# Order of wide and narrow weight products in the gate/up and down tiles of a feed-forward layer

### What is the reference?

```python
def swiglu(h, w_gate, w_up, w_down):
    return (jax.nn.silu(h @ w_gate) * (h @ w_up)) @ w_down

# in each of 4 layers i
x = x + g1 * y
h = modulate(rms_norm_2(x, norm_gain[i, 1]), sh2, sc2)
x = x + g2 * swiglu(h, ffn_w_gate[i], ffn_w_up[i], ffn_w_down[i])
```

### What was edited?

In a gate/up step the four tiles are taken two by two: the wide products of both tiles, then the narrow products of both. In the first seven down steps the wide products of all 22 channel tiles come first and then all narrow ones. There tile_done is now told after the wide products of a piece, so that ScalarE may overwrite the high part; since VectorE may still read that high part, ScalarE waits for w_lo of the step before as well. The eighth down step has the order it had. The number of matmuls, casts and subtractions is unchanged.

```diff
--- before.py
+++ after.py
@@ -693,7 +693,7 @@
 
             def high_product(dst, w, x, start):
 
-                mm(dst[:, :], w, both(*x), start=start, stop=False)
+                return mm(dst[:, :], w, both(*x), start=start, stop=False)
 
             def low_product(dst, w, x, stop):
 
@@ -1369,16 +1369,17 @@
 
                     def gate_up(step):
                         n = n0 + step
-                        for f in range(4):
-
-                            pe.wait_ge(gu_sum, 4 * (GU * i + step - 1) + f + 1)
-                            pe.wait_ge(w_hi, 4 * split_count(i, step) + f + 1)
-                            for k in range(KT):
-                                high_product(bank[f], gu_hi(step, f)[:, k, :], (part["xsq"][:, k, :], part["hT"][:, k, :]), k == 0)
-                            pe.wait_ge(w_lo, 4 * split_count(i, step) + f + 1)
-                            for k in range(KT):
-                                m = low_product(bank[f], part["w_gu"](n, f)[:, k, :], (part["xsq"][:, k, :], part["hT"][:, k, :]), k == KT - 1)
-                            m.then_inc(tile_done if f < 3 else used[n % RING], 1)
+                        for two in ((0, 1), (2, 3)):
+                            for f in two:
+                                pe.wait_ge(gu_sum, 4 * (GU * i + step - 1) + f + 1)
+                                pe.wait_ge(w_hi, 4 * split_count(i, step) + f + 1)
+                                for k in range(KT):
+                                    high_product(bank[f], gu_hi(step, f)[:, k, :], (part["xsq"][:, k, :], part["hT"][:, k, :]), k == 0)
+                            for f in two:
+                                pe.wait_ge(w_lo, 4 * split_count(i, step) + f + 1)
+                                for k in range(KT):
+                                    m = low_product(bank[f], part["w_gu"](n, f)[:, k, :], (part["xsq"][:, k, :], part["hT"][:, k, :]), k == KT - 1)
+                                m.then_inc(tile_done if f < 3 else used[n % RING], 1)
 
                     def first_w(f, k):
 
@@ -1425,28 +1426,34 @@
 
                             pe.wait_ge(x_done, KT * (3 + 2 * i) + step - (RING - 1) + RING * r)
                         b = bank[5 + step % RING]
-                        for f in range(4):
-                            def operands(k):
-
-                                at = (k - parts[f]) * P
-                                return (part["whd"][f][:, at:at + P], part["w_down"](n, f)[:, at:at + P],
-                                        (part["hid_hi"][k // 2][:, k % 2, :], part["hid"][:, k, :]))
-
-                            if step < KT - 1:
+
+                        def operands(f, k):
+
+                            at = (k - parts[f]) * P
+                            return (part["whd"][f][:, at:at + P], part["w_down"](n, f)[:, at:at + P],
+                                    (part["hid_hi"][k // 2][:, k % 2, :], part["hid"][:, k, :]))
+
+                        if step < KT - 1:
+                            for f in range(4):
                                 pe.wait_ge(w_hi, 4 * split_count(i, step, True) + f + 1 + 4 * RING * r)
                                 for k in range(parts[f], parts[f + 1]):
                                     if step == 0:
                                         pe.wait_ge(f_lo, GU * i + k // 2 + 1)
-                                    hi, lo, x = operands(k)
-                                    high_product(b, hi, x, k == 0)
+                                    hi, lo, x = operands(f, k)
+                                    m = high_product(b, hi, x, k == 0)
+                                if f < 3:
+                                    m.then_inc(tile_done, 1)
+                        for f in range(4):
                             pe.wait_ge(w_lo, 4 * split_count(i, step, True) + f + 1 + 4 * RING * r)
                             for k in range(parts[f], parts[f + 1]):
-                                hi, lo, x = operands(k)
+                                hi, lo, x = operands(f, k)
                                 if step < KT - 1:
                                     m = low_product(b, lo, x, k == FT - 1)
                                 else:
                                     m = split_product(b[:, 0:T], (hi, lo), x, k == 0, k == FT - 1)
-                            m.then_inc(tile_done if f < 3 else used[n % RING], 1)
+                            if step == KT - 1 and f < 3:
+                                m.then_inc(tile_done, 1)
+                        m.then_inc(used[n % RING], 1)
 
                     for step in range(KT):
                         down(step, 0)
@@ -1941,6 +1948,8 @@
                         wait_used(act, n0 - 1)
                     elif f < 3:
                         act.wait_ge(tile_done, 3 * split_count(i, step - 1, down) + f + 1 + 3 * RING * r)
+                        if down:
+                            act.wait_ge(w_lo, 4 * split_count(i, step - 1, True) + f + 1 + 4 * RING * r)
                     else:
                         wait_used(act, n - 1, r)
                     if not down and step == 2 and f < 2:
```

### What does the profiler show before the change?

One profiled execution on the slowest core, in us unless ns is written; L12 is line 12 of the kernel. 1 busy time (PEld: TensorE's weight loads), 2 busy tenths in 40 slices (PEclk: granted clock), 3 DMA queues, 4 the chain that ended last, 5 costly groups with the idle time before them and its releaser, 6 DMA issues.

```text
span 1964.3 us, 32850 instructions
## 1 busy us (share of the span) xinstructions
PE 1757.6 (89%) x13662; PEld 1431.1 (73%) x13662; DVE 1185.9 (60%) x2062; ACT 855.7 (44%) x1531; POOL 56.6 (3%) x96
## 2 busy tenths in 40 slices
PE   6999867767767899999999899998999999999998
PEld 4898534434434588888888788887688888988887
DVE  1885201101101487888868888884788886787664
ACT  2565100000000367655445565544565544766552
POOL 0200000000000001000000000000000000000000
PEclk9999989989989899999999999999999999999999
DMA  9788999999999964787763377683178776324533
GB/s 402 286 287 321 403 429 429 427 429 429 429 428 428 410 251 173 284 314 272 270 251 129 112 293 290 255 312 148 60 279 320 269 272 242 134 100 171 206 139 122
DMA packets 42627, 550.31 MB, mean 280 GB/s; under 512 B 5520, under 2 KB 5904, under 8 KB 8080
## 3 DMA queue, kind: packets, MB, share of 16 engines
q1 hardware_dynamic: 34992, 452.13, 58.0%
q0 software_dynamic: 7520, 96.56, 13.0%
HBM read 547.53 MB, written 1.05 MB: 279 GB/s over the span
## 4 chain that ended last, share of the span: by engine, by line
PE 64%; DMA 22%; DVE 10%; ACT 3%; issue 1%; SPq 0%; ACTq 0%; DVEq 0%
PE bank L696 23%; PE bank L686 15%; PE bank L700 12%; DMA ring<-in_moe 10%; DMA ada_ring<-in_moe_side 9%; PE bank L1010 2%; PE bank L671 2%; DVE ring_parts L2472 1%; DMA ring<-in_v 1%; DMA ada_ring<-in_ada_last 1%; DVE ring_parts L2724 1%; PE bank L782 1%; PE bank L1292 1%; PE bank L1163 1%; PE bank L1148 1%
## 5 line engine op out<-in xcount | busy, mean ns | idle before, releaser
L700 PEld LDWEIGHTS bank<-acts,ring_parts 128*128 128x128 f32 x2120 | 298.8, 190 | 23.0
L700 PE MATMUL bank<-acts,ring_parts 128*128 128x256 f32 x2120 | 314.5, 282 | 0.0
L696 PE MATMUL bank<-acts,mixT_parts 128*128 128x512 f32 x1032 | 262.6, 394 | 8.1 <-DVE acts L2786 8.1
L696 PEld LDWEIGHTS bank<-acts,mixT_parts 128*128 128x128 f32 x1032 | 184.3, 189 | 44.6 <-DVE acts L2786 12.8
L2403 DVE TENSOR_TENSOR mixT<-mixT,bank 128x128 f32<-128x128 f32 x32 | 9.2, 288 | 339.4 <-ACT mixT L1671 339.4
L686 PE MATMUL bank<-acts,ring_parts 128*128 128x256 f32 x728 | 204.9, 281 | 0.0
L1462 ACT CAST mixT_parts<-ring 128x1024 fp32r<-128x1024 f32 (+1 forms) x144 | 143.3, 1000 | 80.2 <-PE bank L700 78.3
L696 PE MATMUL bank<-acts,xn_parts 128*128 128x512 f32 x640 | 160.3, 392 | 0.0
L686 PEld LDWEIGHTS bank<-acts,ring_parts 128*128 128x128 f32 x728 | 138.0, 190 | 0.0
L696 PEld LDWEIGHTS bank<-acts,xn_parts 128*128 128x128 f32 x640 | 115.1, 189 | 20.6
L2300 DVE CUSTOM_DVE_ANT_0 ada_ring<-ada_ring,c_row 128x1024 f32<-128x1024 f32 x108 | 127.2, 1220 | 0.0
(11 more groups left out here) (433 smaller groups left out, 3321.1 us busy)
## 6 DMA issues: line engine op xcount, KB each, us to landing
ring<-in_moe SPq DMA_DIRECT2D x48, 2048.0 KB, 27.2
ada_ring<-in_moe_side SPq DMA_DIRECT2D x48, 2048.0 KB, 25.9
ada_ring<-in_ada POOLq DMA_DIRECT2D x45, 2048.0 KB, 10.2
ring<-in_gu SPq DMA_DIRECT2D x44, 2048.0 KB, 9.0
ring<-in_down SPq DMA_DIRECT2D x32, 1408.0 KB, 6.1
ring<-in_qk SPq DMA_DIRECT2D x12, 2048.0 KB, 8.5
ring<-in_out SPq DMA_DIRECT2D x9, 2048.0 KB, 8.1
ring<-in_na SPq DMA_DIRECT2D x8, 2048.0 KB, 9.2
```

Source lines behind the costliest of these rows:

```text
L696: mm(dst[:, :], w, both(*x), start=start, stop=False)
L700: return mm(dst[:, 0:T], w, x[0], start=False, stop=stop)
```

### How fast was the old version?

| | before |
|---|---|
| median of three runs | 1966.45 us |
| the profiled execution's own time | 1966.52 us |
| its span in the profile | 1964.3 us |
| TensorE matmuls busy | 1757.6 us (89%) |
| VectorE busy | 1185.9 us (60%) |
| ScalarE busy | 855.7 us (44%) |
| TensorE on the chain that ended last | 64% of the span |
| high_product's matmuls (L696) idle until the split of hidden activations (L2786) | 9.5 us in 12 waits, the longest 1.7 us |
| matmul clock granted | 0.972 of full speed on average |

### Faster or slower?

New time over old: 1.0089, so slower.

The changed kernel took 1982.70 us in the median of four runs (1981.55 to 1984.54), against 1965.72 us of the kernel before in four runs on the same chip (1963.29 to 1967.11): the ratio is 1.0089, with a 95% interval of 1.0071 to 1.0106. It is slower by 17.0 us. The profiled execution took 1984.54 us, with a span of 1982.3 us, 18.0 us more than before.

A forecast was written before the change was run, and what follows sets the result against it. The prediction took TensorE to bound the feed-forward layers. At the seam, 1.3 us and 1.8 us made 3.1 us per layer, 12.4 us in four layers; it forecast 1978.5 us, range 1970 to 1985 us.

The forecast's parts named there:

- The regrouping itself gains nothing on TensorE: Steady gate/up steps: TensorE gains nothing, since narrow products take 0.119 us each in a row and between wide ones alike.
- Tile 2 of the last gate/up step ends later, and the hidden activations 1.3 us later: Last gate/up step: tile 2 ends 1.84 us later, so ScalarE copies tile 3's half, and hidden activations follow, 1.3 us late.
- 22 narrow products instead of 4 stand behind the last split, 1.8 us: First down step: two wide and 22 narrow products behind the last split make 3.1 us, 1.8 us more than before.
- 3.1 us per layer, 12.4 us in all, nothing gives it back: Between last gate/up and first down step: 3.1 us lost per layer, 12.4 us in four layers, none recovered behind it.
- The strongest way to the other side: the 9.5 us of waits for the splits disappear: Feed-forward splits not delayed, 9.5 us of wide products' waits hidden under regrouped work: 1957 us; chance 0.06 of over 0.2% faster.

### Why was the prediction right, and where its sum was short?

The main cause of the measured 17.0 us is the seam between the last gate/up step and the first down step of each of the four layers. With only this last gate/up step and the first down step put back into their old order, and all else of the change kept, the kernel took 1965.91 us, a ratio of 0.9994 to the kernel before, where the whole change has 1.0089. At full clock the seam is 3.15 us longer: the hidden activations come 1.2 us later, and 22 narrow products instead of 4 stand behind the last of them (1.96 us).

**"The regrouping itself gains nothing on TensorE": right, but for a little.** The argument was that a narrow product takes 0.119 us in a run of narrow ones and between wide ones alike. After the change two gate/up tiles take 3.65 + 1.91 = 5.56 us instead of 2 x 2.79 = 5.58 us, and a down step 7.72 us instead of 7.69 us. With the seam in its old order and all other steps regrouped, layers 2 to 4 are 0.2 us shorter each than before. In the steps away from the seam there was no idle time that an earlier or later deadline could have filled.

**"Tile 2 of the last gate/up step ends later, and the hidden activations 1.3 us later": right, 1.2 us.** The second tile of the last pair (tile 3) is the last that the hidden activations need. ScalarE's copy of its half of the PSUM bank began 1.23 us behind the end of the gate/up products instead of 0.03 us (layer 4). It waits behind the copy of tile 2's half, the SiLU, a cast of hidden activations and a weight cast, which before were done while tile 3 was multiplied (tile 2 is the first of that pair). With the gate/up steps alone regrouped, the seam of layer 4 (from the end of the gate/up products to the start of the second down step) grew from 10.77 to 11.97 us.

**"22 narrow products instead of 4 stand behind the last split, 1.8 us": right, 1.96 us.** With the down steps alone regrouped, the second down step began 3.24 us behind the last split of hidden activations instead of 1.28 us. Before, the narrow products of the first three pieces filled the time in which TensorE waits for VectorE; after, TensorE idles in that time and does them when VectorE has finished.

**"3.1 us per layer, 12.4 us in all, nothing gives it back": right where the clock held; the size was short, since it priced every matmul at full clock.** In layers 1 and 3 the seam grew by 3.15 and 3.16 us, as forecast. In layers 2 and 4 it grew by 4.5 and 5.0 us: there the granted clock fell to 0.50 (1.2 GHz) behind the idle gaps, and the eight wide products ahead of the 22 narrow ones took 3.55 us instead of the 2.28 us of layer 1. With 32 added matmuls in those gaps the clock stayed at 1.00 at all four seams, and layers 2 and 4 were 1.3 and 1.9 us shorter than in the changed kernel. That the gaps bring the fall is therefore likely, from four seams of one profile. The Trainium skill, page "TensorE: Matmul & The Clock Gate", Part 1 (the HAM clock gate), says that the gate sets the clock by how busy the array has been of late; the traces agree in part, with 0.50 in layer 4 behind 9.02 us of which TensorE had been busy for 4.80, and 1.00 where the gaps were filled; but in layers 1 and 3 TensorE idled no less and the clock stayed at 1.00.

The sum by the profiles: four times 3.15 us at full clock make 12.6 us, and the two falls of the clock 3.2 us (1.3 + 1.9); that is 15.8 us. The four layers lost 15.5 us together, since away from the seam layers 2 to 4 each won 0.26 us and layer 1 lost 0.47 us. The forecast of 1978.5 us, 12.8 us above the median of the kernel before, was 4.2 us short. (Its own terms, 12.4 us on top of 1966.45 us, make 1978.9 us.) Some 3 us of that is the clock. The rest is of the size by which the parts that the change doesn't touch differ from run to run: the first of the four layers reached its attention output weights between 779.3 and 784.7 us in six profiled kernels, and at 784.1 us in the one with the old order at the seam, which was as fast as the kernel before. How much of the 17.0 us is owed to that was not separated.

**"The strongest way to the other side: the 9.5 us of waits for the splits disappear": it did not happen.** The rival was that the splits are not delayed and the waits for them are covered by the regrouped work. TensorE's waits for the split of hidden activations grew from 9.5 to 11.8 us instead, and a new one came, for the first down weight's cast (waits of TensorE after: total us, times, longest us):

```profile
PE bank L696 <- DVE acts L2795: 11.8, 12, 1.3
PE bank L696 <- ACT mixT_parts L1469: 5.5, 4, 1.4
```

The new wait is not taken as a cost in itself: the chain that ended last does not run through it, but through ScalarE's late copy and the splits to the wide products behind them.

### What carries over to other kernels?

An order that is neutral in the steady state is judged at its seams: ask what the last products of a stage release, and which of the first products of the next one can run while the slow engine still prepares its operands. Products that need nothing more are best kept as filling for the waits, not gathered behind the last operand. And where a reordering makes TensorE idle several times within some microseconds, give a second sum with the matmuls behind the gaps at the lower clock: here that was 1.3 and 1.9 us in two of four layers.

### What did the runs show of the hardware that was not expected?

At the seam the clock fell in some layers and held in others. The changed kernel lost it in layers 2 and 4 of the profiled run and held it in 1 and 3, with the same instructions and with gaps ahead of the fall that agree within 0.11 us (1.38, 1.29 and 0.76 to 0.87 us); with the down steps alone regrouped it was lost in layers 1 and 2. In the kernel before, where TensorE idles 1.73 us in one piece at the same place and at most 0.35 us in the next, it was not lost at the seam of any layer; nor with the gate/up steps alone regrouped, with idle gaps of 1.38, 1.29 and at most 0.35 us. What decides between the layers was not found.

Twenty-two wide products in a row take 5.10 us in a down step (0.232 us each), sixteen in a gate/up step 3.65 us (0.228 us each); why the down step's are slower was not tried.
